# Decoder block on eight cores: first two key tiles from small pieces, a new load order, 20 gather buffers, and ten matmuls on a zeroed tile

**Profile.** The page is one execution under the profiler, slowest core; times in us unless marked ns, Lnnn a source line. Parts: engine busy times, 40 slices in busy tenths (PEclk is TensorE's granted clock), DMA queues, the critical chain, the costliest instruction groups (busy, mean ns, idle before and its releaser), DMA issues.

```text
span 416.9 us, 3565 instructions; the slowest of 8 cores (411.3 to 416.9 us)
## 1 busy us (share of the span) xinstructions
PE 280.4 (67%) x1288; PEld 131.4 (32%) x1288; DVE 192.1 (46%) x475; ACT 92.0 (22%) x168; POOL 62.4 (15%) x70
## 2 busy tenths in 40 slices
PE   0799999999998999998715443506256543345563
PEld 0587245575233777334413111102011111011110
DVE  0625664524376000204941979478435444434544
ACT  2575813423045312002003011011000000000002
POOL 0000000000000000000450150603433212333200
PEclk9988889989899999999968595956876666686689
DMA  6999999995999999959599999999999999999991
GB/s 100 356 314 318 345 332 342 350 310 206 287 335 345 340 344 347 342 168 303 207 287 341 366 287 331 336 337 339 335 339 341 329 340 336 336 334 331 348 321 50
DMA packets 19602, 128.79 MB, mean 309 GB/s; under 512 B 2304, under 2 KB 2304, under 8 KB 5120
## 3 DMA queue, kind: packets, MB, share of 16 engines
q0 software_dynamic: 9504, 67.11, 47.8%
q1 hardware_dynamic: 9936, 61.44, 44.7%
q10 hardware_dynamic: 144, 0.00, 0.0%
HBM read 128.29 MB, written 0.26 MB: 308 GB/s over the span
## 4 chain that ended last, share of the span: by engine, by line
PE 48%; DMA 28%; DVE 11%; issue 8%; ACT 3%; POOL 1%; DVEq 0%; SPq 0%; POOLq 0%; ACTq 0%
DMA uv<-in_experts,expert 22%; PE bank L924 12%; PE bank L945 6%; PE bank L1191 6%; PE bank L946 6%; PE bank L947 6%; PE bank L1159 4%; DMA uv<-in_experts,last_rows 4%; DMA xT_raw<-in_x_turned 3%; DVE junk_d L877 2%; PE bank L940 2%; PE bank L1091 2%; PE bank L998 1%; DVE spread L888 1%; PE bank L952 1%
## 5 line engine op out<-in xcount | busy, mean ns | idle before, releaser
L1191 PE MATMUL bank<-uv,spread 128*64 128x512 f32 x256 | 84.6, 819 | 100.8 <-DVE spread L888 100.8
L877 DVE CUSTOM_DVE_ANT_0 junk_d<-uv,bank 128x1024 bf16<-128x1024 f32 x64 | 78.1, 1221 | 77.1 <-DMA uv<-in_experts,expert 73.9
L396 POOL DMA_INDIRECT uv<-in_experts,expert x62 | 58.5, 943 | 324.9 <-DVE expert L819 201.5
L1191 PEld LDWEIGHTS bank<-uv,spread 128*64 128x64 f32 x256 | 22.7, 188 | 162.0 <-DVE spread L888 117.9
L924 PE MATMUL bank<-ring,xT_own 128*64 128x512 f32 x192 | 47.5, 644 | 0.0
L587 ACT ACTIVATE hid<-dots,rs 128x4 f32<-128x4 f32 (+2 forms) x20 | 5.9, 296 | 156.2 <-DVE dots L877 156.2
L945 PE MATMUL bank<-xT_hi,kw_hi 128*128 128x512 f32 x64 | 27.7, 433 | 13.9 <-DVE xT_lo L635 13.5
L946 PE MATMUL bank<-xT_lo,kw_hi 128*128 128x512 f32 x64 | 26.9, 420 | 0.0
L947 PE MATMUL bank<-xT_hi,kw_lo 128*128 128x512 f32 x64 | 26.9, 420 | 0.0
L422 ACT ACTIVATE k_rot<-bank 32x512 f32<-32x512 f32 x32 | 18.9, 589 | 26.9 <-PE bank L947 21.9
L924 PEld LDWEIGHTS bank<-ring,xT_own 128*64 128x64 f32 x192 | 13.6, 144 | 28.7 <-issue 28.6
(11 more groups left out here) (183 smaller groups left out, 298.8 us busy)
## 6 DMA issues: line engine op xcount, KB each, us to landing
ring<-in_weights SPq DMA_DIRECT2D x47, 1024.0 KB, 13.0
late<-in_weights SPq DMA_DIRECT2D x4, 1024.0 KB, 22.3
xT_raw<-in_x_turned SPq DMA_DIRECT2D x4, 512.0 KB, 11.7
x_sb<-in_x_tok SPq DMA_DIRECT2D x4, 512.0 KB, 15.9
ring<-in_weights SPq DMA_DIRECT2D x2, 512.0 KB, 9.7
uv<-in_experts,expert POOLq DMA_INDIRECT x62, 19.4
rope_sb<-in_rope_k SPq DMA_DIRECT2D x1, 512.0 KB, 18.8
rows_sb<-in_rows SPq DMA_DIRECT2D x1, 512.0 KB, 13.4
```

The source lines that it names most:

```text
L396: pool.indirect_dma_start(out=dst, out_offset=None, in_=table, in_offset=bass.IndirectOffsetOnAxis(ap=rows, axis=0)).then_inc(landed, 16)
L877: v.tensor_tensor_reduce(junk_d[:], uv[:, s % GSLOTS, 0:D], xd, 1.0, 0.0, ALU.mult, ALU.add, accum_out=dots[:, s:s + 1]).then_inc(dot_done, 1)
L1191: last = pe.matmul(bank[half * OWN:(half + 1) * OWN, 1], w, uv[:, s % GSLOTS, D + half * HALF:D + (half + 1) * HALF], start=False, stop=s ...
```

**Timings so far.**

| | before |
|---|---|
| time, median of 3 runs | 416.3 us (413.33 to 417.15) |
| time of the profiled execution | 418.77 us |
| its span on the slowest core | 416.9 us |
| TensorE matmul busy | 280.4 us, 67% |
| VectorE busy | 192.1 us, 46% |
| ScalarE busy | 92.0 us, 22% |
| GpSimd busy | 62.4 us, 15% |
| moved by DMA | 128.79 MB, mean 309 GB/s |
| of it gathers (queue 0) | 67.11 MB |
| of it loads (queue 1) | 61.44 MB |

**Computes.**

```python
xn = rms_norm(h, norm1_g)
cb, cc, cu, q, k, v, g_conv, g_attn = split(xn @ w_in)        # eight 1024x1024 blocks
y_conv = causal_conv3(cc * cu) gated by cb, @ w_out_conv
y_attn = diff_attention(rope(q), rope(k), v) @ w_out_attn
h = h + (sigmoid(g_conv) * y_conv + sigmoid(g_attn) * y_attn) @ w_o
xn2 = rms_norm(h, norm2_g)
q2 = xn2 @ peer_w_q                                           # 8 heads, two halves of 128
# per head: top 16 of 128 keys in each half, top 16 of the 256 sums,
# expert = i1 * 128 + i2; experts are rows of two tables of 16384 x 1024
y = sum over 8 * 16 experts of gelu(xn2 . u[expert]) * gate * v[expert]
out = rms_norm(h + y, final_norm_g)
```

**Change tried.** The first weight chunk (key tiles 0 and 1) is cut into four pieces of 256 KB, stored one after the other and issued by ScalarE; the turned input comes in five pieces, the first two of one feature block each. ScalarE and VectorE split the pieces as they come, and TensorE computes key tiles 0 and 1 together, six matmuls for each feature block, in `first_keys`. Key tiles 2 and 3 are split into the space of `x_hi`, not that of tiles 0 and 1. The load order has the third key chunk ahead of c and u, and the fourth ahead of b; key tile 4 runs ahead of the c and u projections. The expert rows get 20 buffers: 13 of their own and the 7 places of the ring, once the chunks of expert queries there were used. Before `first_keys`, TensorE runs ten matmuls of 128x512 on a zeroed bf16 tile. Some banks move, and waits are added for them.

```diff
-LOADS = chunks("k", [0, 1]) + [(n, i) for i in range(3) for n in "cu"] + chunks("k", [2]) + [("c", 3), ("u", 3)]
-LOADS += chunks("b") + chunks("k", [3]) + chunks("q") + chunks("gc") + chunks("ga")
+LOADS = chunks("k", [0, 1, 2]) + [(n, i) for i in range(CHUNKS) for n in "cu"]
+LOADS += chunks("k", [3]) + chunks("b") + chunks("q") + chunks("gc") + chunks("ga")
...
-KEY_TILE_BANKS = (0, 1, 2, 3, 0, 1, 0, 1)
-X_PARTS = 4
+KEY_TILE_BANKS = (0, 1, 2, 3, 5, 1, 2, 3)
+HALO_BANK = 0
+X_PARTS = (range(0, 1), range(1, 2), range(2, 4), range(4, 6), range(6, 8))
+K_PARTS = 4
+IDLE_MM = 10
+K_PART = CHUNK // K_PARTS
 PAIRS = H // 2
-GSLOTS = 11
+UV_SLOTS = 13
+GSLOTS = UV_SLOTS + RING
...
+        RING_ORDER = [RINGED.index((f"p{u}", part)) % RING for u in range(UNITS) for part in range(CHUNKS // 2)][1:]
+
+        def uv_slot(s):
+
+            n = s % GSLOTS
+            return uv[:, n] if n < UV_SLOTS else ring[:, RING_ORDER[n - UV_SLOTS]]
...
-                sp.dma_start(chunk_in(name, part), weights[LOADS.index((name, part))]).then_inc(chunk_sem(name, part), 16)
-
-
-            sp.dma_start(k_raw(0), weights[0][:, 0:K_TILE]).then_inc(chunk_sem("k", 0), 16)
-            for k in range(X_PARTS):
-                feats = slice(k * DC // X_PARTS, (k + 1) * DC // X_PARTS)
-                sp.dma_start(xT_raw[:, feats], x_turned[:, feats]).then_inc(xT_in[k], 16)
-            sp.dma_start(k_raw(1), weights[0][:, K_TILE:CHUNK]).then_inc(k0_in, 16)
+                sp.dma_start(chunk_in(name, part), weights[LOADS.index((name, part)) - 1]).then_inc(chunk_sem(name, part), 16)
+
+
+            for k, feats in enumerate(X_PARTS):
+                src = x_first[k].unsqueeze(1) if k < 2 else x_rest[k - 2]
+                sp.dma_start(xT_raw[:, feats.start:feats.stop], src).then_inc(xT_in[k], 16)
             for name, part in LOADS[1:]:
-                load(name, part)
+                if (name, part) == ("k", 1):
+                    sp.dma_start(k_raw(2), weights[0][:, 0:K_TILE]).then_inc(k1_in, 16)
+                    sp.dma_start(k_raw(3), weights[0][:, K_TILE:CHUNK]).then_inc(chunk_sem("k", 1), 16)
+                else:
+                    load(name, part)
                 if (name, part) == ("k", 1):
                     for b in range(TB):
                         sp.dma_start(x_sb[:, b], x_tok[b]).then_inc(x_in[b], 16)
                     sp.dma_start(const_sb[:], consts).then_inc(const_in, 16)
+                if (name, part) == ("k", 2):
                     sp.dma_start(rope_sb[:], rope_k).then_inc(rope_in, 16)
                     sp.dma_start(xT_own[:], x_turned_own).then_inc(x_own_in, 16)
...
+                if UV_SLOTS <= s < GSLOTS:
+
+                    pool.wait_ge(w_used, sec_done(f"p{(s - UV_SLOTS + 1) // 2}"))
                 if s >= GSLOTS:
 
                     pool.wait_ge(y_mm, s - GSLOTS + 1)
-                gather(uv[:, s % GSLOTS], experts, expert[:, s // TOPK, s % TOPK:s % TOPK + 1], uv_in[s % GSLOTS])
+                gather(uv_slot(s), experts, expert[:, s // TOPK, s % TOPK:s % TOPK + 1], uv_in[s % GSLOTS])
...
-            act.dma_start(param_sb[:, 0:DC], params[:, 0:DC]).then_inc(g1_in, 16)
+            for k in range(K_PARTS):
+                act.dma_start(k0_part(chunk_in("k", 0), k), k_first[k]).then_inc(k0_in[k], 16)
+                if k == 0:
+                    act.dma_start(param_sb[:, 0:DC], params[:, 0:DC]).then_inc(g1_in, 16)
...
-                if t >= 2:
-                    act.wait_ge(k_mm, t - 1)
-                copy(kw_hi[:, t % 2], k_raw(t)).then_inc(kw_hi_done, 1)
+                act.wait_ge(*(landed("k", t // 2) if t != 2 else (k1_in, 16)))
+                if t >= 4:
+                    act.wait_ge(k_mm, 2 if t < 6 else t - 1)
+                copy(key_tile(t)[0], k_raw(t)).then_inc(kw_hi_done, 1)
...
-            split_hi(0)
-            act.wait_ge(g1_in, 16)
-            for c in range(DC):
-                act.wait_ge(xT_in[c * X_PARTS // DC], 16)
-                copy(xT_hi[:, c], xT_raw[:, c], scale=g1[:, c:c + 1]).then_inc(xT_hi_done, 1)
-            split_hi(1)
+            kw_hi_flat, kw_lo_flat = (t[:].rearrange("p t n -> p (t n)") for t in (kw_hi, kw_lo))
+            for k in range(K_PARTS):
+                act.wait_ge(k0_in[k], 16)
+                copy(k0_part(kw_hi_flat, k), k0_part(chunk_in("k", 0), k)).then_inc(k0_hi_done, 1)
+                if k == 0:
+                    act.wait_ge(g1_in, 16)
+                for c in (2 * k, 2 * k + 1):
+                    act.wait_ge(xT_in[[c in feats for feats in X_PARTS].index(True)], 16)
+                    copy(xT_hi[:, c], xT_raw[:, c], scale=g1[:, c:c + 1]).then_inc(xT_hi_done, 1)
             split_hi(2)
-            squares(0)
-            squares(1)
             split_hi(3)
-            squares(2)
-            squares(3)
+            for b in range(TB):
+                squares(b)
             act.wait_ge(eps_set, 1)
             act.wait_ge(n1_sq, TB)
             act.activation(std[:], stat[:], ACT.Sqrt, scale=1.0 / D, bias=eps[:, 0:1]).then_inc(n1_std, 1)
-            for t in range(4):
-                rotate(t)
+            rotate(0)
+            split_hi(4)
+            rotate(1)
+            split_hi(5)
+            rotate(2)
+            rotate(3)
 
             act.wait_ge(n1_rs, 1)
             for b in range(TB):
                 copy(x_hi[:, b], x_sb[:, b], scale=rs_1[:, b:b + 1]).then_inc(x_hi_done, 1)
-            split_hi(4)
-            split_hi(5)
-
             rotate(4)
...
+            v.memset(idle_in[:], 0.0).then_inc(idle_set, 1)
...
-            split_lo(0)
-            dve.wait_ge(g1_in, 16)
-            for c in range(DC):
-                dve.wait_ge(xT_hi_done, c + 1)
-                v.scalar_tensor_tensor(xT_lo[:, c], xT_raw[:, c], g1[:, c:c + 1], xT_hi[:, c].bitcast(F32),
-                                       ALU.mult, ALU.subtract).then_inc(xT_lo_done, 1)
-            split_lo(1)
+                dve.wait_ge(kw_hi_done, t - 1)
+                hi, lo = key_tile(t)
+                v.tensor_tensor(lo, k_raw(t), hi.bitcast(F32), ALU.subtract).then_inc(kw_lo_done, 1)
+
+
+            kw_hi_flat, kw_lo_flat = (t[:].rearrange("p t n -> p (t n)") for t in (kw_hi, kw_lo))
+            for k in range(K_PARTS):
+                dve.wait_ge(k0_hi_done, k + 1)
+                v.tensor_tensor(k0_part(kw_lo_flat, k), k0_part(chunk_in("k", 0), k),
+                                k0_part(kw_hi_flat, k).bitcast(F32), ALU.subtract).then_inc(k0_lo_done, 1)
+                if k == 0:
+                    dve.wait_ge(g1_in, 16)
+                for c in (2 * k, 2 * k + 1):
+                    dve.wait_ge(xT_hi_done, c + 1)
+                    v.scalar_tensor_tensor(xT_lo[:, c], xT_raw[:, c], g1[:, c:c + 1], xT_hi[:, c].bitcast(F32),
+                                           ALU.mult, ALU.subtract).then_inc(xT_lo_done, 1)
             split_lo(2)
 
             split_lo(3)
 
 
+            dve.wait_ge(n1_sq, TB)
+            inverse_root(rs_1[:], stat[:], D, n1_std).then_inc(n1_rs, 1)
+            split_lo(4)
...
+            def first_keys():
+
+                w_hi, w_lo = (x[:].rearrange("p t n -> p (t n)").rearrange("p (c t n) -> p c t n", c=DC, t=2)
+                              for x in (kw_hi, kw_lo))
+                for c in range(DC):
+                    pe.wait_ge(k0_hi_done, c // 2 + 1)
+                    pe.wait_ge(xT_hi_done, c + 1)
+                    for t in range(2):
+                        pe.matmul(bank[:, KEY_TILE_BANKS[t]], w_hi[:, c, t], xT_hi[:, c], start=c == 0, stop=False)
+                    pe.wait_ge(k0_lo_done, c // 2 + 1)
+                    for t in range(2):
+                        pe.matmul(bank[:, KEY_TILE_BANKS[t]], w_lo[:, c, t], xT_hi[:, c], start=False, stop=False)
+                    pe.wait_ge(xT_lo_done, c + 1)
+                    for t in range(2):
+                        last = pe.matmul(bank[:, KEY_TILE_BANKS[t]], w_hi[:, c, t], xT_lo[:, c],
+                                         start=False, stop=c == DC - 1)
+                last.then_inc(k_mm, 2)
...
-            keys(0)
-            keys(1)
+            pe.wait_ge(idle_set, 1)
+            for _ in range(IDLE_MM):
+                pe.matmul(bank[:, 7], idle_in[:, 0:P], idle_in[:], start=True, stop=True)
+            first_keys()
             keys(2)
             keys(3, row_factors)
+            keys(4)
             pe.wait_ge(own_ready, 1)
             for part in range(CHUNKS):
                 project_part("c", part, 4, own_x)
                 project_part("u", part, 6, own_x)
+                if part == 0:
+                    pe.wait_ge(k_ready, 1)
                 project_halo(part)
-                if part == 2:
-                    keys(4)
             keys(5)
             pe.wait_ge(cu_ready, 1)
             turn(4, cu)
             pe.wait_ge(halo_ready, 2)
+            pe.wait_ge(k_ready, 5)
```

(88 more changed lines are left out.)

**Effect.** Change in run time: -1.4%.

The kernel after takes 410.17 us (median of 14 runs), the kernel before, beside it, 416.53 us; the ratio is 0.9861, 95% interval 0.9833 to 0.9889. The profiled execution of the kernel after took 412.16 us, with a span of 410.3 us on its slowest core, core 0. In a part of the executions two or more cores ran at a lower clock and the time was 13 to 21 us longer, whatever the kernel; ratios and the run counts of the experiments leave those out.

A forecast was written before the change was run, and what follows sets the result against it. Input arrival was taken to bound the first 27 us and full DMA engines the gather stage; 416.3 less 5.5 us for earlier first tiles and 0.5 us for buffers gave about 410.3 us, between 405.5 and 415.5.

The forecast's parts named there:

- the first term: Loading front: key tiles 0 and 1 finish earlier, at 21 us, taking 5.5 us off the total time.
- the second: Gather stage: twenty buffers in place of 11 take 0.5 us off the total time.
- First tiles done at about 21 us instead of 26.7 us: Front: 3.1 MB land at about 16.5 us, plus about 4.5 us for last splits and 12 to 18 matmuls.
- The first half: Front: the first two key tiles are done at 21 us.
- The head start is carried to the end whole: From first tiles to end: TensorE hardly waits before the first gather, the end lies a fixed stretch behind it; 5.5 us less.
- The part of the prediction that looked at the order: New load order: first c and u chunks sit behind 8.4 MB, u's landing at about 39 us, wanted at about 40.5 us.
- c and u chunks wanted at 40.5 us and landed at 39 us, "close, but holds": After key tile 4: u's first chunk ends at 10.5 MB, about 39 us at 320 GB/s, before TensorE wants it.
- The rival: c and u chunks 3 us late for each of four pairs: 12 us, 422 us; slower by over 1% given 0.08.
- Twenty buffers bring 0.5 us, as the DMA engines are full in the gather stage: Gather stage: twenty buffers in place of 11 add little, 0.5 us, as DMA engines are full already, share 0.99.
- The idle matmuls take nothing, and save about 1 us only where data do not hold TensorE up: Start of TensorE: no cost; about 1 us of slow start saved only where data do not hold it up.

**Why the prediction was right, and where two terms offset each other.**

**The main cause.** The time fell by 6.4 us, from 416.5 to 410.2 us, because the gather stage, in which the DMA engines are full and whose bytes do not change, begins earlier and is no longer interrupted. It begins earlier by the front: small first pieces, the first two key tiles computed together, and a load order in which key tile 4 fills TensorE's wait for c and u chunks, 4.4 us together (414.6 us with only the idle matmuls and the 20 buffers on the old kernel, 410.2 us with all). It is not interrupted thanks to the 20 gather buffers, 3.6 us (413.8 us with 11 buffers put back alone). The ten idle matmuls added alone to the old kernel took 1.4 us in the other direction (417.9 us, two runs). Along one path: 416.5, with idle matmuls 417.9, with buffers too 414.6, with pieces and joint tiles too 413.6, with the new order too 410.2 us. Without the idle matmuls the steps come out smaller, 2.3 us for the buffers (414.2 us, one run) and 2.2 us for the front (411.96 us), so the two causes are surer than their sizes.

**The forecast of the time** was 410.3 us, by 5.5 us from the earlier first tiles and 0.5 us from the buffers. That the time came out within 0.2 us of it is luck: the first term was too large, the second too small, and the two errors offset each other.

**First tiles done at about 21 us instead of 26.7 us.** The first half held: they were done at 20.2 to 22.3 us on the eight cores. The "before" was read on core 6, one of the latest of its execution. There the eight cores were done at 23.8 to 27.4 us, and with idle matmuls and 20 buffers on the old front, at a granted clock of 1.00, at 23.2 to 27.8 us. Both make 25.4 us in the mean, against 21.4 us in the kernel after, so the head start was 4 us.

**The head start is carried to the end whole.** This is the step that failed. With pieces and joint tiles in place and the old load order put back, the kernel took 413.6 us, only 1.0 us less than with the old front, which is not clear of noise; TensorE idled 3.2 us more between 20 and 60 us, with a DMA share of 1.00. TensorE ran ahead of a full load queue and only waited for it sooner. The part of the prediction that looked at the order asked whether it would cost; putting it in brought 3.4 us (3.0 us by the ratios to the kernel before, uncertain by nearly 2 us), and key tile 4's work (5.9 us in the profile of before) now stands where TensorE waited. Whether the new order would bring as much behind the old front was not run. TensorE waited at most 1.3 us for chunks there (idle matmuls and 20 buffers on the old kernel), so there was less to fill.

The Trainium skill, "DMA: Bandwidth & Descriptors", section "Where 436 GB/s comes from", puts HBM's limit at about 358 GB/s for a core; the traces agree over stretches of 25 us: those at a DMA share of 0.98 or above moved 303 to 353 GB/s. Single stretches of 10 us read up to 389 GB/s (core 4 of the kernel before, from 235 us).

**c and u chunks wanted at 40.5 us and landed at 39 us, "close, but holds".** Nearly: the first c chunk began at 39.34 us on core 0, and TensorE waited 1.3 to 5.1 us in all for chunks of the ring on the eight cores, where it had waited for none in the profile of before and up to 1.5 us in later executions of the old front. The rival, in which the chunks come 3 us late for each pair, 12 us and 422 us in all, did not come.

**Twenty buffers bring 0.5 us, as the DMA engines are full in the gather stage.** Mis-sized: 3.6 us with the new front, 3.3 us with the old one. The DMA share of 0.99 was read from 300 to 350 us, past the place, and on the slowest core alone, which showed 1.01 from 235 to 245 us. On core 5 of the same execution, 1 us shorter in span, it was 0.55 there. With 11 buffers in the new kernel, core 1 could issue no gather for 24.73 us, since its first dot product began at 223.77 us, 28 us behind its first gather, and its DMA share from 195 to 245 us was 0.90, where 20 buffers give 0.97. The front neither helps nor hurts this: with 11 buffers the late first dot products came 24.6 to 28.5 us behind the first gather with the new front, and 25.3 to 29.3 us behind it with the old one.

**The idle matmuls take nothing, and save about 1 us only where data do not hold TensorE up.** Not settled. With them taken out of the kernel after alone, it took 411.96 us (4 runs), 1.8 us more, with a granted clock from 20 to 110 us that stayed at 0.97 to 1.00; but in the traces the first two key tiles are done at 21.5 us in the mean without and at 21.4 us with them, the first gathers start at 193.3 and 193.7 us, and the last dot products at 397.9 and 397.6 us. So no stretch was found that holds these 1.8 us, and the two kernels were not timed beside each other.

What they do at the front shows in two cores of the kernel after. TensorE's timeline on core 4, and below on core 1 (x2 marks two matmuls in a row):

```profile
1.19 4.45 PE L1066 MATMUL bank<-idle_in 128*128 128x512 bf16 x10 [1.19 <-DVE idle_in L644]
7.33 0.70 PE L1016 MATMUL bank<-xT_hi,kw_hi 128*128 128x512 f32 x2 [1.69 <-ACT xT_hi L457]
7.88 0.62 PE L1019 MATMUL bank<-xT_hi,kw_lo 128*128 128x512 f32 x2
8.34 0.61 PE L1022 MATMUL bank<-xT_lo,kw_hi 128*128 128x512 f32 x2
```

```profile
1.20 4.45 PE L1066 MATMUL bank<-idle_in 128*128 128x512 bf16 x10 [1.20 <-DVE idle_in L644]
8.69 1.19 PE L1016 MATMUL bank<-xT_hi,kw_hi 128*128 128x512 f32 x2 [3.05 <-ACT xT_hi L457]
9.68 1.05 PE L1019 MATMUL bank<-xT_hi,kw_lo 128*128 128x512 f32 x2
...
13.66 0.63 PE L1016 MATMUL bank<-xT_hi,kw_hi 128*128 128x512 f32 x2
```

On core 4 the first real matmul comes 1.69 us after the last idle one, and pairs take 0.62 us within the first microsecond: the full clock, 2.4 GHz. On core 1 it comes 3.05 us after, and pairs take 1.05 us, the 1.2 GHz level, for some 4 us. Of the eight cores only 4 and 7, whose first data came first, went on at the full clock; cores 0 and 2 began at it and were at the lower level within 2 us. The Trainium skill, "TensorE: Matmul & The Clock Gate", section "What's actually happening", says that the throttled state is the default and that activity releases it; these two cores agree.

**What to carry to other kernels.**

Where both an engine and its load queue are near full, as here from 20 to 60 us, an earlier start is worth little unless the order of the work uses it: place work whose data is already there where the engine would otherwise overtake the queue. Read a stage's DMA share at its start and on more than the slowest core, as a neighbour within 1 us may be held by a different hole; and size a ring of buffers by the longest time in which its consumer may be late, not by the mean of the stage. A profile that is slower than its kernel's median may carry a lower granted clock that explains nothing of the kernel, so a second profile of the old state is worth a run before a theory is built on that clock.

**What the runs showed that was not expected.**

- In the profiled execution of the kernel before the granted clock was 0.86 to 0.88 from 20 to 50 us on every core, and in later executions of the same old front it was 1.00 there. Its lowest windows, from 50 us on, were at 0.81. Cores 4 and 5 of one later execution, of 430.59 us, came down to 0.81 too, from 70 us on, while the other six stayed at 1.00. And TensorE of all eight cores is busy for over 90% of the stretch from 25 to 110 us in every profiled execution, yet in the six others none of the stretches of 10 us that were read was below 0.83.
- ScalarE stood idle for 11.0 to 22.5 us ahead of the third query unit, on cores 4 to 7 in the profile of before and on cores 0 to 3 in that of after, with no releaser on the core (18.94 us on core 0 of the kernel after). The idle time begins within 3 us of the first gather. In every later kernel it was on cores 0 to 3, 11.0 to 15.6 us long with 11 buffers and up to 25.2 us with 20, and the first dot product of these cores then came 24.6 to 29.3 us and 29.6 to 38.7 us behind the first gather. So more buffers go with a longer delay while they bridge it; what holds the engine was not found.
- The first matmul of the old front started at 9.5 to 13.5 us on the eight cores of one execution; with pieces of 256 KB that are stored one after the other it was 7.1 to 8.8 us in the kernel after, and 6.6 to 10.9 us over the other executions with the pieces.
